# k's second copy by DMAs from GpSimd, and the stacks of k and q in turns

### What does this kernel compute?

```python
hx = rms_norm(x, norm_w[l]) * (1.0 + scale_x) + shift_x      # hc likewise, of the context
px = project(hx, w_in[l])                                     # B, C, u, z_a, q, k, v, z_b, g_a, g_b
q_x = rope_2d(px[4].reshape(B_, S_, 8, 64), cos, sin)         # 8 query heads of 64
k_x = rope_2d(px[5].reshape(B_, S_, 2, 64), cos, sin)         # 2 key heads of 64
attn_x = latent_attention(q_x, k_x, v_x, k_c, v_c, attn_sink[l])   # +-128 tokens and all of the context
out_x = mixer_output(px, attn_x, conv_w[l], w_a_out[l], w_b_out[l], w_o[l])  # gated conv + attention
x = x + gate_x * out_x
```

### Which lines change?

In both layers ScalarE and VectorE write k's halves only in the head's own 64 partitions. GpSimd waits for each part's low half and then starts DMAs that copy both halves to the other 64 partitions, one for each head and run of columns: eight in layer 0, four in layer 1. The scores wait for these as well. In layer 0 the order of the stacks changes from q, q, k, k, k to k, q, k, q, k.

```diff
-                it += stacks + [("stack", keys, n) for n in range(3)]
+                it += [("stack", keys, 0), stacks[0], ("stack", keys, 1), stacks[1], ("stack", keys, 2)]
...
+        k_doubled = sem("k_doubled")
...
+        def doublings(layer):
+
+            ks = [plan.find("k", n, 0) for n in range(layer + 1)]
+            return 16 * KV_HEADS * sum(len(key_cols(t, part)) for t in ks for part in t.parts)
...
-            for at in range(len(plan.items)):
+            for at, item in enumerate(plan.items):
+                if item[0] == "stack" and item[1].kind == "k":
+
+                    t, part = item[1], item[1].parts[item[2]]
+                    pool.wait_ge(st_lo, part.stack + 1)
+                    for a, b, n in key_cols(t, part):
+                        for g in range(KV_HEADS):
+                            own, other = slice(g * HD, (g + 1) * HD), slice((1 - g) * HD, (2 - g) * HD)
+                            pool.dma_start(kS[other, :, g, b:b + n], kS[own, :, g, b:b + n])\
+                                .then_inc(k_doubled, 16)
...
-                        for half in (0, HD):
-                            last = act.activation(kS[half:half + HD, 0, g, b:b + n],
-                                                  roped(t, part)[g * HD:(g + 1) * HD, a:a + n], ACT.Copy)
+                        own = slice(g * HD, (g + 1) * HD)
+                        last = act.activation(kS[own, 0, g, b:b + n], roped(t, part)[own, a:a + n], ACT.Copy)
...
-                            for half in (0, HD):
-                                last = dve.tensor_tensor(kS[half:half + HD, 1, g, b:b + n], r[own, a:a + n],
-                                                         kS[own, 0, g, b:b + n].bitcast(F32), ALU.subtract)
+                            last = dve.tensor_tensor(kS[own, 1, g, b:b + n], r[own, a:a + n],
+                                                     kS[own, 0, g, b:b + n].bitcast(F32), ALU.subtract)
...
                     pe.wait_ge(st_lo, max(part.stack for part in stacked) + 1)
+                    pe.wait_ge(k_doubled, doublings(st.layer))
```

### What did one profiled run look like?

How to read it: one execution, slowest core, us unless ns; L and a number is a source line. 1 busy time by engine, 2 the same in 40 slices (tenths; PEclk the granted TensorE clock), 3 DMA queues, 4 the chain that set the end, 5 groups by cost and what they waited for, 6 DMA issues and landing times.

```text
span 740.5 us, 15516 instructions; the slowest of 8 cores (734.7 to 740.5 us)
## 1 busy us (share of the span) xinstructions
PE 683.5 (92%) x5410; PEld 655.0 (88%) x5410; DVE 388.5 (52%) x875; ACT 272.4 (37%) x590; POOL 26.1 (4%) x21
## 2 busy tenths in 40 slices
PE   2569998999999999999999999999899789899995
PEld 1469887899999999999999999999899789899995
DVE  0344766657656576647554631335434884564423
ACT  4332653333443343434433422124334554233212
POOL 0000000000000000000000000000016500000000
PEclk9777999999999999999999999999899989899998
DMA  8655231131122311221313594433266245576661
GB/s 229 229 190 210 86 115 41 46 115 58 58 87 86 115 58 58 86 87 58 105 67 114 164 334 158 156 130 115 85 187 213 86 171 183 163 235 215 193 238 30
DMA packets 27772, 99.13 MB, mean 134 GB/s; under 512 B 2992, under 2 KB 4656, under 8 KB 27568
## 3 DMA queue, kind: packets, MB, share of 16 engines
q1 hardware_dynamic: 27552, 95.50, 38.5%
q10 hardware_dynamic: 144, 2.63, 1.1%
HBM read 97.59 MB, written 0.52 MB: 133 GB/s over the span
## 4 chain that ended last, share of the span: by engine, by line
PE 77%; DVE 9%; issue 6%; ACT 4%; DMA 2%; SPq 1%; DVEq 1%; ACTq 0%
PE pp L1482 17%; PE pp L1484 16%; PE pp L1483 16%; PE pp L1492 11%; PE pS L1618 3%; PE pM L1520 2%; DMA xo<-xo_in 2%; PE pS L1604 2%; PE pS L1605 2%; PE pp L1629 1%; PE pp L1630 1%; PE pM L1531 1%; DVE kS L1085 1%; PE pp L1562 1%; DVE hf L1116 1%
## 5 line engine op out<-in xcount | busy, mean ns | idle before, releaser
L1482 PE MATMUL pp<-hS,ws 128*128 128x256 f32 (+2 forms) x768 | 242.3, 315 | 3.8 <-DVE hS L697 2.0
L1484 PE MATMUL pp<-hS,ws 128*128 128x256 f32 (+2 forms) x768 | 238.4, 310 | 0.0
L1483 PE MATMUL pp<-hS,ws 128*128 128x256 f32 (+2 forms) x768 | 237.9, 310 | 0.0
L1482 PEld LDWEIGHTS pp<-hS,ws 128*128 128x128 f32 x768 | 145.2, 189 | 9.6 <-issue 9.5
L1483 PEld LDWEIGHTS pp<-hS,ws 128*128 128x128 f32 x768 | 145.8, 190 | 0.1
L1484 PEld LDWEIGHTS pp<-hS,ws 128*128 128x128 f32 x768 | 145.5, 189 | 0.0
L811 ACT ACTIVATE ws<-raw 128x1024 fp32r<-128x1024 f32 x51 | 53.8, 1056 | 29.7 <-PE pp L1484 29.6
L1104 DVE TENSOR_TENSOR ws<-raw,ws 128x1024 fp32r<-128x1024 f32 x47 | 57.3, 1220 | 11.6 <-ACT ws L811 11.5
L970 ACT ACTIVATE tg<-pp 128x384 f32<-128x384 f32 (+2 forms) x48 | 18.4, 384 | 95.8 <-PE pp L1484 73.3
L1399 DVE TENSOR_TENSOR pt<-pS,pt 128x512 fp32r<-128x512 f32 (+1 forms) x56 | 31.4, 608 | 20.6 <-ACT pt L1027 20.5
L1482 PE MATMUL pp<-yS,ws 128*128 128x384 f32 (+1 forms) x128 | 40.5, 316 | 0.0
(11 more groups left out here) (198 smaller groups left out, 1101.6 us busy)
## 6 DMA issues: line engine op xcount, KB each, us to landing
raw<-wt SPq DMA_DIRECT2D x108, 512.0 KB, 4.1
mid<-wt SPq DMA_DIRECT2D x29, 512.0 KB, 4.4
more<-wt SPq DMA_DIRECT2D x29, 512.0 KB, 4.7
early<-wt SPq DMA_DIRECT2D x6, 512.0 KB, 5.7
xs<-xs_in SPq DMA_DIRECT2D x4, 642.0 KB, 9.3
x<-xs_in ACTq DMA_DIRECT2D x1, 2568.0 KB, 16.7
xo<-xo_in SPq DMA_DIRECT2D x4, 254.0 KB, 12.1
out<-h_own SPq DMA_DIRECT2D x2, 256.0 KB, 2.5
```

The costliest lines, as they stand in the source:

```text
L1482: pe.matmul(o, hi, a[:, 0, k, c], start=first, stop=False)
L1483: pe.matmul(o, hi, a[:, 1, k, c], start=False, stop=False)
L1484: last = pe.matmul(o, lo, a[:, 0, k, c], start=False, stop=end)
```

### How long did it take before?

| | |
|---|---|
| median of 3 runs | 741.58 us (741.48 to 742.57) |
| span of the profiled execution | 740.5 us (cores 734.7 to 740.5) |
| PE busy | 683.5 us, 92% of the span |
| DVE busy | 388.5 us, 52% |
| ACT busy | 272.4 us, 37% |
| POOL busy | 26.1 us, 4%, 21 instructions |
| HBM | 133 GB/s over the span |
| the chain that ended last | PE 77%, DVE 9%, issue 6%, ACT 4%, DMA 2% |

### What was expected?

TensorE was taken to bound the kernel, so only its waits beside the stacks could pay: 741.6 - 1 (layer 0) - 2.5 (layer 1) = 738.1 us, with 735.5 to 742 in 8 of 10 cases.

### What happened to the run time?

The edit cost 0.85% of the run time.

| | before | after |
|---|---|---|
| median of 6 runs | 741.93 us | 747.94 us |
| ratio, 95% interval | | 1.0085 (1.0071 to 1.0099) |
| span of the profiled execution | 740.5 us | 746.0 us (cores 741.6 to 746.0) |
| DVE, ACT busy | 388.5, 272.4 us | 383.6, 267.3 us |
| DMA in the chain that ended last | 2% | 4% |

What follows compares the result with a forecast made beforehand.

Steps and rivals of the forecast that it cites:

- What the shorter stacks give: Both layers: writing each k half once ends layer 0's last subtraction at about 109, not 114.5 us; layer 1's conv 3.1 sooner.
- The four transfers, ready to start at about 627 us, should have landed: Layer 1: scores come 6 us after the th wait, so k's copies are there by then; gain 3 us, put at 2.5.
- a transfer of 256 KB at the kernel's end: Price of a copy: the trace had no GpSimd transfer; the nearest, 256 KB, landed in 2.5 us.
- The prediction's strongest way to a slower kernel: GpSimd transfers take several times SyncE's; layer 0's scores wait 5 us longer, layer 1's wait too: 744 us; chance of slower 0.12.
- the 1 us guessed: Layer 0's last part: about 1 us to issue each of four transfers, one behind the other.
- a gain of 1 us forecast: Layer 0: last copy lands 4 to 6.5 us behind the last subtraction, at 113 to 115.5; gain 0 to 1.7 us, likeliest 1.

### Why was the prediction wrong?

Forecast were 738.1 us, 3.5 less than the 741.6 it started from, with a range of 735.5 to 742; measured were 747.94, 6.0 more than the 741.93 of the kernel before. The main cause: in layer 1 the copies of k shared the DMA engines with weight loads of 512 KB and landed 8 to 12 us after their issue, so TensorE stood 8.0 us at the scores on the slowest core, 4.8 to 8.1 over all. With those loads held back until the copies had landed, and nothing else changed, the copies landed in about 3 us (median), that wait was gone, and the kernel was 0.43% faster than before (ratio 0.9957, 0.9934 to 0.9979) instead of 0.85% slower. That run was made in a later session than the two times above, at a lower clock, and the changed kernel itself was not measured there. In the same session the copies among unheld loads, in layer 1 alone, landed in 5.8 to 9.5 us on the slowest core and made the kernel 3.4 us slower than before.

- **What the shorter stacks give: right, but for the clock.** The prediction put the last subtraction of layer 0 5.5 us sooner; counted from TensorE's last matmul ahead of the wait it came 5.6 us sooner, on every core. In layer 1, where TensorE waits for th, a product for the gated convolution that VectorE makes behind k's subtractions, the prediction took 3.1 us off the wait of 3.86; 0.80 was left. With the copies left out altogether the kernel was 1.41% faster, 10.5 us, more than the 8.2 us of waits that went away (5.1, and 3.1 of the 3.86). TensorE runs at a lower clock behind a wait: the 32 matmuls behind the one for th took 5.4 to 6.7 us over the cores (6.20 on core 4, at a granted clock of 0.60), and 3.81 on all, at 1.00, when the wait was short. That part the prediction did not count.
- **"The four transfers, ready to start at about 627 us, should have landed": the step that failed.** It took the 6 us between the th wait and layer 1's scores from the profile of before. Those 6 us were the 32 matmuls at the lowered clock; at 3.81 us they brought TensorE to the scores at 632.7, not at about 635. And it priced a copy by a transfer of 256 KB at the kernel's end. The stretch it was to run in had the DMA engines busy 0.70 of the time already, at 230 GB/s (620 to 638 us of before). There the 192 KB copies took 8.3 us and the 128 KB ones 10.7 (medians), the last 12.27, to 640.28.
- **Not GpSimd's way of sending.** The prediction's strongest way to a slower kernel, at 744 us, was a transfer from GpSimd several times as long as SyncE's, by slow descriptors, small rows or weight loads ahead of it. Of these three it was the loads. GpSimd needed 0.58 to 0.72 us to issue a copy, less than the 1 us guessed; its layer 0 copies of 193 KB landed in 3.2 us. The same copies from ScalarE's queue (0.60 to 0.76 us to issue) took 6.6 and 10.6 us in layer 1 as well, with a wait of 7.1 us, on the slowest core. The Trainium skill, "Trainium Kernel Development and Optimization", Key Constraints, says that DMAs from the three queues run on the same 16 DMA engines and interleave, and that several issuers only save issue time; these runs agree.
- **Why a small copy suffers so much.** From 626.25 us, when the first copy was issued, to 640.28 the loads in flight, three more issued from 628.12 on and the 0.66 MB of copies landed together. The Trainium skill, "DMA: Bandwidth & Descriptors", Queues, rings and completion order, says that each engine takes turns between its queues packet by packet. The DMA queues of the changed kernel between 617 and 645 us (packets, MB, share):

```profile
q1 hardware_dynamic: 1440, 5.24, 62.3%
q0 software_dynamic: 576, 0.66, 10.8%
```

  A packet of the loads is 3.6 KB on average, one of the copies 1.1 KB. By turns of that size the copies would get about a quarter of the rate while loads are queued, an estimate from these two sizes; at the 278 GB/s of those 14 us their 0.66 MB would take 9 to 10 us. They took 14, and were a sixth of the 3.98 MB moved. So the packet sizes can explain a part at most, and that they do is argued, not tried.
- **Layer 0: a gain of 1 us forecast, 0.9 us lost.** The prediction had the last copy land 4 to 6.5 us behind the last subtraction. With the loads held back it did, 4.2 us behind it, and TensorE waited 3.75 us instead of 5.1. In the changed kernel it was 7.3 us on the slowest core, and the wait 6.8 us (4.2 to 6.9 over all cores). The difference is one weight load, set free early by the shorter stacks and issued at 110.10 us while the fourth of the last copies was being issued; that copy landed 5.0 us after its issue instead of 2.0. Why it costs cores 3, 5 and 7 so much less was not followed. With the change in layer 0 alone the cores were 0.9 us slower than before (756.6 against 755.7), with it in layer 1 alone 3.4 us (759.3 against 755.9).

The sum in the first session can be read from distances that a drift at the start doesn't touch. On core 2 it is 17.0 us before and 18.1 after from the last matmul ahead of layer 0's scores to the first turn of the probabilities (their transposes, the next step behind the scores), and 25.9 and 31.9 from the turn of v in layer 1 to that layer's first turn of the probabilities. The loss in layer 1 is 5.3 to 6.6 us on cores 0, 2 and 4, which wait longest (7.9 to 8.1 us), and 1.4 to 4.4 us on the others. The slowest core sets the time. Of the 7.1 us on core 2, 5.5 are in its span (740.5 to 746.0); the rest came back outside these two stretches, 0.9 us of it ahead of the first, and was not followed.

```profile
621.01 0.71 PE L1587 MATMUL pS<-ident,vraw 128*128 128x128 f32 x5
...
646.93 1.25 PE L1618 MATMUL pS<-ident,prob 128*128 128x128 f32 x10
```

```profile
620.18 0.71 PE L1600 MATMUL pS<-ident,vraw 128*128 128x128 f32 x5
...
652.11 1.25 PE L1632 MATMUL pS<-ident,prob 128*128 128x128 f32 x10
```

The first fence is the timeline of the kernel before on core 2, the second that of the changed kernel: 25.92 and 31.93 us.

### What carries over to other kernels?

Price a DMA on the critical path by what the DMA engines have to do in its own stretch (the windows of the stretch, the issues with their times to landing), not by the shortest transfer of the kernel: the same copy took 3 us with the loads held back and 8 to 12 us among them. A prefetch whose data is needed much later can be held back behind such a copy by one wait; the kernel with it was 0.43% faster than the kernel before, where the change without it had been 0.85% slower in the first session. And when a wait goes away, look at what it was hiding: work behind it runs at the higher clock and comes sooner to the next wait.

### What did the runs show of the hardware?

- What a stop costs beyond its length. Behind the wait of 5.1 us in layer 0 the granted clock was 0.53 from 114.7 to 118 us in the kernel before (nearly all at the level of 1.2 GHz, not of 2.4), and behind the shorter wait of 3.75 us it was 0.50 from 112 to 118 us with the loads held back. From the last matmul ahead of the scores to the first turn of the probabilities it was 15.6 to 17.1 us over the eight cores with the wait of 5.1, 14.2 to 15.7 with 3.75, and 8.6 without one. On core 2 the stop of the kernel before cost 17.0 - 8.6 = 8.4 us, of which 5.1 were the wait. Cores with the same wait differ by up to 1.5 us, as the low clock lasts longer on some: on core 4 it ended between 118 and 119 us in both kernels, on core 2 between 120 and 121 in the kernel before and between 116 and 117 with the loads held back.

```profile
114.70:118.00 3.30, 3.28 (x15) 0.53 0.00 0
```

```profile
112.00:118.00 6.00, 6.00 (x27) 0.50 0.27 87
```

  The first line is the kernel before, the second the one with its loads held back, both on core 4: stretch, length, PE busy, granted clock, DMA share, GB/s.
- The clock in the experiments' sessions. With the loads held back TensorE was granted 0.81 from 655 to 740 us (core 2), and was busy all of the time; in the first session the kernel before had 0.97 there and the changed one 1.00. A wait in layer 1 is worth less at that clock. From the turn of v to the first turn of the probabilities it was 24.0 us with the loads held back against 26.7 with layer 1 as before, 2.7 us. The 25.9 of the kernel before in the first session and the 21.2 of a core at the full clock with the copies left out differ by 4.7. That would account for 2.0 of the 2.4 us that the gain of the held loads, 3.9, was short of the 6.3 expected.
